# A hybrid decoder block on one core: transposing the raw input, moving the expert-bias loads, and running the last pair of experts by quarters

## Chip, core and metric

One core of a Trainium2 chip runs the whole block in one launch, in float32. The metric is device time in microseconds, the median of several executions. Engines go by the names of the profile: PE is TensorE (PEld its weight loads), DVE is VectorE, ACT is ScalarE, POOL is GpSimd, SP is SyncE, which here only issues DMAs.

## What is computed

```python
h = rms_norm(x, norm1_gain)                        # x: (1, 256, 1024)
proj = h @ w_in                                    # 1024 x 5632
u_ssm, q, k, v, g_ssm, g_attn = split(proj)
y = s5_ssm(u_ssm, ...)                             # 32 groups, 64 states, a scan over 256 tokens
ssm_out = gelu(y) * sigmoid(gelu(y) @ w_glu + b_glu)
attn_out = diff_attention(q, k, v, ...)            # 8 heads, causal, q and k normed
merged = sigmoid(g_ssm) * (ssm_out @ w_proj_ssm) + sigmoid(g_attn) * (attn_out @ w_proj_attn)
x = x + merged @ w_out
h2 = rms_norm(x, norm2_gain)
# top 4 of 32 experts; h2 @ w1 + b1, clamped SwiGLU, @ w2 + b2, weighted by the gates
out = x + moe_ffn(h2, w_router, b_router, w1, b1, w2, b2)
```

The norm's scale of a token is one number per row of x, so it can be applied behind the product with w_in as well as ahead of it.

## The kernel before

**Layout.** 256 tokens stand as two tiles of 128 rows (tt). x_acc holds x. hT holds the normed input transposed, 8 tiles of 128 features by 256 tokens. ring has 16 slots of 1 MB for the weights that pass through. PSUM is bank[0] to bank[3] (bank01, bank23), t_bank, y_bank and pair (two banks).

**The start.** SP loads x (line 424), then rows of gains and biases (prow_loads, 13 small loads shared between SP and ACT) and the first weight piece. ACT and DVE sum the squares of x (L616, L866), ACT takes the root (L619), DVE the reciprocal x_rs (L869) and scales x into h_tok (L871). PE transposes h_tok (L1389) into four banks and, after the second, prow and g2_row into t_bank (L1395, L1396). DVE copies that to pcol, a column for each gain or bias, and to g2_col (L877, L878), and DVE and ACT evict the transposed input to hT with norm1's gain (L883, L624).

**The front.** in_piece (L1430) multiplies hT by pieces of w_in, two pieces to a chunk of 512 columns: chunk 0 is u, the next ones v, q and k, and the last four the gates. SP streams the pieces through four slots, each when an earlier piece is used (stream_piece). ssm_matrices (L1398) transposes the S5 matrices b and c after chunk 0, before DVE builds the powers of the transition. ACT evicts u, v and the gates; for q and k it squares (L689), and DVE multiplies by the reciprocal norms (norm_qk, L953). DVE runs one state tile of the scan in a slot of PE's loop (state_tile), read from bu_banks that PE fills (inputs, L1462). Heads of the attention run among the gate pieces, then the projections, w_out, the second norm, the router, ranks and the first gather (L1638).

**The experts.** They run in 16 pairs. For a pair PE puts the biases into four banks (first_bias, L1653, from b1_all, which b1_load fills with four DMAs), adds w1's eight steps k (L1740), transposes the activation, multiplies by w2 in two halves m (L1779) and combines the result of the pair before into x_acc. ring slots come free as w1 and w2 are used; SP waits for w1_used and w2_used and loads the next pair (load_block). DVE clamps and multiplies (L1259 and on), ACT takes sigmoids and evicts.

**The last pair** has code of its own on every engine (last_pair, L811, L1323, L1790): w1 in rows for k=6, 7, w2 in halves and rows, the activation in two halves of 512 columns (turn_act, four transposes each), the preload of x_acc into t_bank and y_bank ahead of k=6 (L1815), and the transposes of sel_g that give put between two groups of w2 products (L1847).

**Order.** Every engine's program is a written order with semaphores. On SP the four loads b1_load and one row of w2 stand behind the four w1 loads that wait for the w_out pieces to be used:

```python
for i, (k, x) in zip(range(P_WOUT, N_PIECES), ((7, 0), (6, 1), (7, 1), (6, 0))):
    sp.wait_ge(piece_used, i + 1)
    w1_load(sp, 0, x, k, x, 0)
sp.wait_ge(sout_ready, 1)
b1_load(sp)
```

## Time and profile before

| | us |
|---|---|
| median of 3 runs (1226.27 to 1227.98) | 1226.42 |
| the profiled execution | 1227.16 |
| its span, first to last instruction | 1225.4 |
| PE busy | 1135.9 (93%) |
| DVE busy | 385.5 (31%) |
| ACT busy | 160.5 (13%) |
| POOL busy | 23.4 (2%) |

The kernel moves 441.06 MB, 360 GB/s over the span. A busy share is an average over stages with different limits; a stage's limit is read from the waits in it. The chain of waits follows the work that ended last back to the start, step by step to what released it. Granted clock is the share of TensorE's full clock that the throttle let through (1.00 is 2.4 GHz, 0.50 is 1.2 GHz).

### The profile page before, as it was taken

The page shows a single profiled execution, that of the slowest core. Times are in us where ns is not written, and L with a number is a line of the kernel's source. Part 1 is how long each engine was busy: PE and PEld are TensorE (multiplying, and loading weights), DVE is VectorE, ACT ScalarE, POOL GpSimd, SP SyncE. Part 2 cuts the span into 40 slices and gives each one's busy share as a digit, 9 for nine tenths or more (in the row PEclk, how much of TensorE's full clock was granted, in tenths as well). Part 3 has the DMA queues.
Part 4 walks back from the last instruction along what each step waited for, and adds up shares of the span by engine and source line. Part 5 has one row for each costly group of instructions (what it writes and reads, how often), then busy time and mean ns, then how long its engine had stood idle before and what let it go on. Part 6 is the DMA issues. An engine that isn't in the chain of part 4 may idle for free.

```text
span 1225.4 us, 13150 instructions
## 1 busy us (share of the span) xinstructions
PE 1135.9 (93%) x5115; PEld 476.7 (39%) x5115; DVE 385.5 (31%) x985; ACT 160.5 (13%) x389; POOL 23.4 (2%) x41
## 2 busy tenths in 40 slices
PE   6999998999999999989898989898998989897997
PEld 3444454545344342424233333323242424242432
DVE  6899996213112430303021121202030303030302
ACT  2333445211000010101000000000000000010101
POOL 5200000000000000000000000000000000000000
PEclk9999999999999999999999999999999999999999
DMA  9444336757899999999999999999999999999996
GB/s 289 151 137 133 109 103 234 295 192 250 328 374 429 423 427 427 427 428 428 428 428 428 429 431 428 428 429 428 428 428 429 428 428 428 428 430 429 427 421 248
DMA packets 50884, 441.06 MB, mean 360 GB/s; under 512 B 5141, under 2 KB 5346, under 8 KB 24098
## 3 DMA queue, kind: packets, MB, share of 16 engines
q1 hardware_dynamic: 49498, 439.77, 87.1%
q0 software_dynamic: 592, 0.67, 0.4%
q8 instruction: 22, 0.36, 0.1%
q10 hardware_dynamic: 760, 0.15, 0.1%
q14 instruction: 12, 0.10, 0.0%
HBM read 439.54 MB, written 1.05 MB: 360 GB/s over the span
## 4 chain that ended last, share of the span: by engine, by line
PE 67%; DMA 30%; SPq 1%; ACT 1%; DVE 1%; issue 0%; DVEq 0%; ACTq 0%
DMA ring<-in_w_exp 29%; PE pair L1779 16%; PE bank L1740 14%; PE bank L1426 12%; PE pair L1426 4%; PE t_bank L1696 3%; PE y_bank L1696 2%; PE pair L1712 2%; PE bank L1757 1%; PE pair L1836 1%; PE bank L1616 1%; PE pair L1616 1%; PE bank L1802 1%; PE t_bank L1712 1%; PE y_bank L1712 1%; PE pair L1559 1%
## 5 line engine op out<-in xcount | busy, mean ns | idle before, releaser
L1740 PE MATMUL bank<-ring,zT 128*64 128x512 f32 x1904 | 437.2, 611 | 65.1 <-DMA ring<-in_w_exp 64.8
L1740 PEld LDWEIGHTS bank<-ring,zT 128*64 128x64 f32 x1904 | 141.9, 140 | 358.0 <-issue 303.1
L1259 DVE TENSOR_SCALAR uu<-bank 128x512 f32<-128x512 f32 x30 | 20.8, 692 | 623.7 <-PE bank L1740 623.7
L1779 PE MATMUL pair<-ring,sg 128*64 128x512 f32 x944 | 209.3, 594 | 0.0
L1779 PEld LDWEIGHTS pair<-ring,sg 128*64 128x64 f32 x944 | 68.0, 137 | 134.6 <-issue 134.6
L1426 PE MATMUL bank<-ring,hT 128*128 128x512 f32 x256 | 117.0, 602 | 0.0
L794 ACT ACTIVATE sg<-uu 128x512 f32<-128x512 f32 x30 | 18.9, 630 | 493.7 <-DVE uu L1259 493.7
L1426 PEld LDWEIGHTS bank<-ring,hT 128*128 128x128 f32 x256 | 46.9, 192 | 53.3 <-issue 53.2
L809 ACT COPY sg<-pair 128x512 f32<-128x512 f32 x30 | 17.6, 587 | 193.2 <-PE pair L1779 193.2
L1426 PE MATMUL pair<-ring,hT 128*128 128x512 f32 x96 | 42.5, 595 | 0.0
L1696 PEld LDWEIGHTS t_bank<-sg,qs 128*128 128x128 f32 x240 | 29.4, 196 | 12.2 <-issue 12.2
L1696 PE MATMUL t_bank<-sg,qs 128*128 128x128 f32 x240 | 32.3, 288 | 0.0
L1696 PE MATMUL y_bank<-sg,qs 128*128 128x128 f32 x240 | 30.7, 281 | 0.0
L1802 PE MATMUL bank<-ring,zT 128*64 128x512 f32 x128 | 28.3, 595 | 1.8 <-DMA ring<-in_w_exp 1.8
L1696 PEld LDWEIGHTS y_bank<-sg,qs 128*128 128x128 f32 x240 | 29.4, 196 | 0.0
L1712 PE MATMUL pair<-sg 128*128 128x512 f32 x60 | 28.7, 598 | 0.0
L1426 PE MATMUL bank<-ring,qs 128*128 128x512 f32 x64 | 28.1, 594 | 0.3 <-ACT qs L764 0.3
L1238 DVE TENSOR_TENSOR x_acc<-x_acc,pair 128x1024 f32<-128x1024 f32 x15 | 18.3, 1222 | 30.6 <-PE pair L1712 30.6
L1426 PEld LDWEIGHTS pair<-ring,hT 128*128 128x128 f32 x96 | 17.8, 190 | 21.6 <-issue 21.6
L798 ACT COPY sg<-bank 128x512 f32<-128x512 f32 x30 | 16.1, 588 | 72.6 <-PE bank L1757 72.6
L860 DVE TENSOR_TENSOR tmp<-ring,tmp 128x512 f32<-128x512 f32 x32 | 20.7, 689 | 0.5
L860 DVE TENSOR_TENSOR uu<-uu,sg 128x512 f32<-128x512 f32 x32 | 20.7, 686 | 0.1
(354 smaller groups left out, 875.9 us busy)
## 6 DMA issues: line engine op xcount, KB each, us to landing
ring<-in_w_exp SPq DMA_DIRECT2D x172, 2048.0 KB, 26.3
ring<-in_w_exp SPq DMA_DIRECT2D x34, 1024.0 KB, 9.3
ring<-in_w_in SPq DMA_DIRECT2D x22, 1024.0 KB, 5.2
ring<-in_w_proj_attn SPq DMA_DIRECT2D x4, 1024.0 KB, 9.8
ring<-in_w_out SPq DMA_DIRECT2D x4, 1024.0 KB, 5.1
ring<-in_w_proj_ssm SPq DMA_DIRECT2D x2, 1024.0 KB, 8.7
ring<-in_w_exp SPq DMA_DIRECT2D x4, 512.0 KB, 23.6
x_acc<-in_x SPq DMA_DIRECT2D x1, 1024.0 KB, 5.4
```

The costliest lines, as they stand in the source:

```text
L794: nc.scalar.activation(s_act[:, N * b:N * b + N], g_act[:, N * b:N * b + N], ACT.Sigmoid, scale=1.702).then_inc(sig_ready, 1)
L809: nc.scalar.copy(y_sb[:, N * c:N * c + N], ps_y[:, c, :]).then_inc(y_ready, 1)
L860: return V.tensor_tensor(out, a, b, ALU.mult)
L1238: V.tensor_tensor(acc, acc, pair[:, :, :], ALU.add).then_inc(added, 1)
L1259: V.tensor_scalar(ga, hid[:, :, :, 0], 7.0, None, ALU.min).then_inc(g_ready, 1)
L1426: ins = T.matmul(outs[tt], lhs[:, k0 + k, P * tt:P * tt + P], w_[:, k, :], start=start and k == 0, stop=stop and k == 3)
L1616: ins = T.matmul((pair, bank01)[n][:, tt, :], hT[:, 4 * kh + k, P * tt:P * tt + P], w_[:, k, :], start=(kh == 0 and k == 0), stop=(kh == 1 ...
L1696: ins = T.matmul(ps_xg[b][:, P * k:P * k + P], h2[:, tt, cols], sel[:, tt, :], start=(tt == 0), stop=(tt == 1))
L1712: ins = T.matmul(ps, put[:, tokens], y_sb[:, cols], start=not bias, stop=True)
L1740: ins = T.matmul(hid[n][h, :], xT[:, k, h], w1_piece(i, k, x, odd)[:, N * n:N * n + N], start=False, stop=(k == W1P - 1))
L1779: ins = T.matmul(ps_y[h, c, :], actT[:, f, h], w_, start=(f == 0), stop=(f == KT - 1))
L1802: ins = T.matmul(hid[n][h, :], xT[:, k, h], w1_piece(i, k, x, odd)[:, N * n:N * n + N], start=False, stop=(k == W1P - 1))
```

## The change

Three parts, which touch different stages.

**The start.** PE transposes x_acc itself as soon as x is there. The evictions to hT still apply norm1's gain; x_rs is applied where the products leave PSUM: ACT's evictions of u, v and the gates become activations with a scale, its squares of q and k get the scale, and DVE's product with the reciprocal norms takes a third operand (scalar_tensor_tensor). Of the 13 small loads four (norm1's gain, the two lambdas, log_dt) count for prow_in, all from ACT's queue; nine count for late_in. Their transposes (rows 96 and on of prow, and g2_row) move from the start to ssm_matrices, and ACT copies them (late_ready); sub_gain and the router's scaling on DVE wait for that.

**The bias loads.** b1_load and the w2 row are issued right behind the first w_out piece.

**The last pair.** w1's k=4, 5 come as single rows as well. The preload and the transposes for put go in front of k=4, with put in pair. w1's last step signals each of its four banks; DVE, ACT and PE take the activation in four quarters of 256 columns, with w2 loaded to match (w2_quarter), and the quarters' transposes stand between groups of w2 products.

```diff
-            for row, src in prow_loads[5:9]:
-                sp.dma_start(row, src).then_inc(prow_in, 16)
...
-            for row, src in prow_loads[9:]:
-                sp.dma_start(row, src).then_inc(prow_in, 16)
+            for row, src in prow_loads[5:8] + prow_loads[12:13]:
+                sp.dma_start(row, src).then_inc(late_in, 16)
...
             for i in range(P_WOUT, N_PIECES):
                 stream_piece(i)
+                if i == P_WOUT:
+                    sp.wait_ge(sout_ready, 1)
+                    b1_load(sp)
+                    sp.dma_start(w2_row(0, 0, 0, 1, 0).unsqueeze(1), w2_rows(0, 0)[:, 1:2, :]).then_inc(w2_row_in, 16)
...
-                    if last and kk == W1P // 2 - 1:
+                    if last and kk >= W1P // 4:
+                        first_row_in = (w1_row_in, w1_part_in)[kk - W1P // 4]
                         for j in range(2):
                             for x in range(2):
-                                w1_load(sp, i, es[x], 2 * kk + j, x, odd, w1_in[kk] if j else w1_part_in)
+                                w1_load(sp, i, es[x], 2 * kk + j, x, odd, w1_in[kk] if j else first_row_in)
...
+                            sp.dma_start(w2_piece(i, 0, x, half, odd), w2_quarter(es[x], half)).then_inc(
+                                w2_in[0] if half else w2_part_in[0], 16)
...
-            for row, src in prow_loads[0:5]:
+            for row, src in prow_loads[3:4] + prow_loads[0:3]:
                 act.dma_start(row, src).then_inc(prow_in, 16)
+            for row, src in prow_loads[4:5] + prow_loads[8:12]:
+                act.dma_start(row, src).then_inc(late_in, 16)
...
+            act.wait_ge(late_ps, 1)
+            nc.scalar.copy(pcol[:, BG:P], t_bank[:, BG:P]).then_inc(late_ready, 1)
+            nc.scalar.copy(g2_col[:, :], y_bank[:, 0:KT]).then_inc(late_ready, 1)
...
-                        nc.scalar.copy(u_tok[:, tt, :], ps[:, tt, :]).then_inc(chunk_read, 1)
+                        nc.scalar.activation(u_tok[:, tt, :], ps[:, tt, :], ACT.Identity,
+                                             scale=x_rs[:, tt:tt + 1]).then_inc(chunk_read, 1)
...
-                        nc.scalar.activation(sq[:, tt, :], ps[:, tt, :], ACT.Square).then_inc(qk_sq, 1)
+                        nc.scalar.activation(sq[:, tt, :], ps[:, tt, :], ACT.Square, scale=x_rs[:, tt:tt + 1]).then_inc(qk_sq, 1)
...
+            def turned(i, q):
+                act.wait_ge(*in_last(actT_ps, q_turned, i, q))
+                nc.scalar.copy(actT[:, 2 * q:2 * q + 2, :],
+                               quarter_bank[q][:, 0:S].rearrange("p (f n) -> p f n", f=2)).then_inc(
+                                   in_last(actT_ready, q_actT, i, q)[0], 1)
...
+                nc.scalar.copy(put, pair[:, 0, 0:S]).then_inc(put_ready, 1)
+                for q in range(4):
+                    cols = slice(S * q, S * q + S)
+                    act.wait_ge(*in_last(g_ready, q_g, i, q))
+                    nc.scalar.activation(s_act[:, cols], g_act[:, cols], ACT.Sigmoid,
+                                         scale=1.702).then_inc(in_last(sig_ready, q_sig, i, q)[0], 1)
+                    if q:
+                        turned(i, q - 1)
+                turned(i, 3)
...
+            dve.wait_ge(prow_in, 16 * 4)
+            V.tensor_copy(prow[LDT:LDT + NST, :].rearrange("j (g p) -> j g p", g=2),
+                          ldt2[LDT:LDT + NST, :].unsqueeze(2).to_broadcast([NST, 2, 64])).then_inc(prow_ready, 1)
...
-            step(V.reciprocal(x_rs, x_std))
-            for tt in range(TT):
-                V.tensor_scalar(h_tok[:, tt, :], x_acc[:, tt, :], x_rs[:, tt:tt + 1], None, ALU.mult).then_inc(h_ready, 1)
...
-            V.tensor_copy(pcol[:, :], t_bank[:, 0:P]).then_inc(pcol_ready, 1)
-            V.tensor_copy(g2_col[:, :], t_bank[:, P:P + KT]).then_inc(pcol_ready, 1)
-            dve.wait_ge(pcol_ready, 2)
+            V.tensor_copy(pcol[:, 0:BG], t_bank[:, 0:BG]).then_inc(pcol_ready, 1)
+            dve.wait_ge(pcol_ready, 1)
...
+            dve.wait_ge(x_sq, 1)
+            V.reciprocal(x_rs, x_std).then_inc(h_ready, 1)
...
-                    mul(qn[:, tt, :].rearrange("p (g d) -> p g d", d=64),
-                        chunk_bank(n + 1)[:, tt, :].rearrange("p (g d) -> p g d", d=64),
-                        n_rs[:, 8 * tt:8 * tt + 8].unsqueeze(2).to_broadcast([P, 8, 64])).then_inc(qk_n, 1)
+                    V.scalar_tensor_tensor(qn[:, tt, :].rearrange("p (g d) -> p g d", d=64),
+                                           chunk_bank(n + 1)[:, tt, :].rearrange("p (g d) -> p g d", d=64), x_rs[:, tt:tt + 1],
+                                           n_rs[:, 8 * tt:8 * tt + 8].unsqueeze(2).to_broadcast([P, 8, 64]), ALU.mult,
+                                           ALU.mult).then_inc(qk_n, 1)
...
+            dve.wait_ge(late_ready, 2)
+            mark(V.tensor_scalar(sub_gain, pcol[:, SG:SG + 1], 1.0 - LAMBDA_INIT, None, ALU.mult))
...
+                for q in range(4):
+                    dve.wait_ge(*((q_hid, 1), (hid_ps, i + 1), (q_hid, 2), (w1_used, (i + 1) * W1P))[q])
+                    hid = bank[q].rearrange("p (n w) -> p n w", w=2)
+                    cols = slice(S * q, S * q + S)
+                    ga, ua = g_act[:, cols], u_act[:, cols]
+                    V.tensor_scalar(ga, hid[:, :, 0], 7.0, None, ALU.min).then_inc(in_last(g_ready, q_g, i, q)[0], 1)
+                    V.tensor_scalar(ua, hid[:, :, 1], 7.0, -7.0, ALU.min,
+                                    ALU.max).then_inc(in_last(hid_read, q_read, i, q)[0], 1)
+                    dve.wait_ge(*in_last(g_ready, q_g, i, q))
+                    dve.wait_ge(*in_last(hid_read, q_read, i, q))
+                    V.scalar_tensor_tensor(ua, ua, 1.0, ga, ALU.add,
+                                           ALU.mult).then_inc(in_last(um_ready, q_um, i, q)[0], 1)
+                    dve.wait_ge(*in_last(um_ready, q_um, i, q))
+                    dve.wait_ge(*in_last(sig_ready, q_sig, i, q))
+                    mul(ua, ua, s_act[:, cols]).then_inc(in_last(act_ready, q_act, i, q)[0], 1)
...
-            pe.wait_ge(h_ready, 2)
+            pe.wait_ge(x_in, 16)
             for b in range(4):
                 for k in (2 * b, 2 * b + 1):
                     for tt in range(TT):
                         ins = T.transpose(bank[b][:, S * (k % 2) + P * tt:S * (k % 2) + P * tt + P],
-                                          h_tok[:, tt, P * k:P * k + P], ident[:, :])
+                                          x_acc[:, tt, P * k:P * k + P], ident[:, :])
                 ins.then_inc(hT_ps, 1)
-                if b == 1:
+                if b == 0:
                     pe.wait_ge(prow_ready, 1)
-                    for j in range(2):
-                        T.transpose(t_bank[:, bass.ds(P + j, 4, step=2)], g2_row[:, bass.ds(j, P, step=2)], ident[0:4, 0:4])
-                    T.transpose(t_bank[:, 0:P], prow[:, :], ident[:, :]).then_inc(pcol_ps, 1)
+                    T.transpose(t_bank[:, 0:BG], prow[0:BG, :], ident[0:BG, 0:BG]).then_inc(pcol_ps, 1)
...
+                pe.wait_ge(late_in, 16 * 9)
+                pe.wait_ge(pcol_ready, 1)
+                T.transpose(t_bank[:, 96:P], prow[96:P, :], ident[96:P, 96:P])
+                for j in range(2):
+                    ins = T.transpose(y_bank[:, bass.ds(j, 4, step=2)], g2_row[:, bass.ds(j, P, step=2)], ident[0:4, 0:4])
+                ins.then_inc(late_ps, 1)
...
-                    if k == W1P - 2:
+                    if k == W1P // 2:
                         pe.wait_ge(added, 2 * i)
                         for tt in range(TT):
                             T.matmul(ps_xg[tt][:, :], ident[:, :], x_acc[:, tt, 0:N], start=True, stop=False)
+                        pe.wait_ge(selg_ready, 4 * i + 4)
+                        for tt in range(TT):
+                            ins = T.transpose(pair[:, 0, P * tt:P * tt + P], sel_g[:, tt, :], ident[:, :])
+                        ins.then_inc(put_ps, 1)
+                        pe.wait_ge(w1_row_in, 32)
+                    elif k == W1P - 2:
                         pe.wait_ge(w1_part_in, 64)
-                    elif k % 2 == 0:
+                    elif k % 2 == 0 or k == W1P // 2 + 1:
                         pe.wait_ge(w1_in[k // 2], i * 32 + 64)
                     w1_products(k, range(4)).then_inc(w1_used, 1)
                 pe.wait_ge(w1_in[W1P // 2 - 1], i * 32 + 64)
-                w1_products(W1P - 1, (0, 1)).then_inc(hid_ps, 1)
-                w1_products(W1P - 1, (2, 3)).then_inc(w1_used, 1)
-
-                def turn_act(m):
-                    pe.wait_ge(act_ready, 2 * i + m + 1)
-                    pe.wait_ge(hid_read, 2 * i + m + 1)
-                    for f in range(4):
-                        cols = bass.ds(N * m + f, P, step=4)
-                        ins = T.transpose(ps_act[:, m, P * f:P * f + P], u_act[:, cols], ident[:, :])
-                    ins.then_inc(actT_ps, 1)
+                w1_products(W1P - 1, (0,)).then_inc(q_hid, 1)
+                w1_products(W1P - 1, (1,)).then_inc(hid_ps, 1)
+                w1_products(W1P - 1, (2,)).then_inc(q_hid, 1)
+                w1_products(W1P - 1, (3,)).then_inc(w1_used, 1)
+
+                def turn_act(q):
+                    pe.wait_ge(*in_last(act_ready, q_act, i, q))
+                    pe.wait_ge(*in_last(hid_read, q_read, i, q))
+                    for j in range(2):
+                        cols = bass.ds(S * q + j, P, step=2)
+                        ins = T.transpose(quarter_bank[q][:, P * j:P * j + P], u_act[:, cols], ident[:, :])
+                    ins.then_inc(in_last(actT_ps, q_turned, i, q)[0], 1)
...
                 turn_act(0)
-                pe.wait_ge(actT_ready, 2 * i + 1)
+                pe.wait_ge(*in_last(actT_ready, q_actT, i, 0))
+                pe.wait_ge(put_ready, i + 1)
                 pe.wait_ge(w2_part_in[0], 32)
-                for c in range(2):
-                    w2_products(c, (0, 1))
+                w2_products(0, (0, 1))
                 turn_act(1)
-                pe.wait_ge(selg_ready, 4 * i + 4)
-                for tt in range(TT):
-                    ins = T.transpose(ps_put[:, P * tt:P * tt + P], sel_g[:, tt, :], ident[:, :])
-                ins.then_inc(put_ps, 1)
+                w2_products(1, (0, 1))
+                turn_act(2)
+                pe.wait_ge(*in_last(actT_ready, q_actT, i, 1))
                 pe.wait_ge(w2_in[0], i * 32 + 64)
                 w2_products(0, (2, 3))
+                turn_act(3)
                 w2_products(1, (2, 3)).then_inc(w2_used, 1)
-                pe.wait_ge(actT_ready, 2 * i + 2)
+                pe.wait_ge(*in_last(actT_ready, q_actT, i, 2))
                 pe.wait_ge(w2_part_in[1], 32)
                 for c in range(2):
                     w2_products(c, (4, 5))
+                pe.wait_ge(*in_last(actT_ready, q_actT, i, 3))
```

## Rows read from the trace of the kernel before

**Rows 1.** The page, 40 slices of 30.6 us: DMA busy share in tenths.

```profile
DMA  9444336757899999999999999999999999999996
```

**Rows 2.** Chain of waits in order of time: start us, us, what.

```profile
0.80 5.40 DMA x_acc<-in_x
6.34 1.22 DVE sg L866
...
9.87 1.94 PE bank L1389 x8
11.81 0.33 PE t_bank L1395 x2
...
14.25 14.74 PE bank L1426 x32
...
67.21 0.87 PE bank L1448 x8
...
206.03 1.07 ACT sg L716 x2
...
296.81 5.49 DMA mats<-in_b_exp
...
307.08 13.88 PE bank L1740 x64
...
355.10 1.04 PE bank L1653 x16
...
463.02 23.79 DMA ring<-in_w_exp
...
1206.61 10.45 PE pair L1836 x48
```

**Rows 3.** Windows: stretch, length, engines' busy us, granted clock, DMA share, GB/s.

```profile
355.00:360.00 5.00, 5.00 (x38) 1.59 (x38) 0.00 (x0) 0.59 (x1) 0.00 (x0) 1.00 0.80 275
```

**Rows 4.** Timeline of the start: start, us, engine, line, operation, tiles, [idle before].

```profile
2.39 0.60 ACTq L613 DMA_DIRECT2D prow<-in_norm_gain  x1
...
10.07 0.32 DVE L874 COPY prow<-ldt 16x128 f32<-16x128 f32 x1 [0.34 <-DMA g_row<-in_norm_gain]
```

**Rows 5.** Queues, 3.4 to 6 us: packets, MB, share; issues: KB, landing.

```profile
q10 hardware_dynamic: 120, 0.02, 4.6%
...
ring<-in_ssm_c_im ACTq DMA_DIRECT2D x8, 16.0 KB, 6.4
```

**Rows 6.** ACT by line to 310 us: count, busy, mean ns, idle before.

```profile
L716 ACT COPY sg<-bank 128x512 f32<-128x512 f32 x8 | 4.3, 589 | 3.1 <-PE bank L1426 3.1
...
L645 ACT ACTIVATE ring<-pair,pcol 128x512 f32<-128x512 f32 x4 | 2.5, 684 | 11.0 <-PE pair L1448 11.0
```

**Rows 7.** Timeline, 299 to 302 us.

```profile
299.06 1.11 PE L1638 MATMUL y_bank<-sg,qs 128*128 128x128 f32 x8
...
300.36 0.39 PE L1630 MATMUL pair<-route,before 128*128 128x32 f32 x2
...
301.31 0.42 DVE L1181 TENSOR_SCALAR sg<-iota,route 128x64 f32<-128x64 f32 x2
```

**Rows 8.** Windows, 303 to 304 us, columns as in rows 3.

```profile
303.00:304.00 1.00, 1.00 (x16) 0.12 (x1) 0.00 (x0) 0.00 (x0) 0.00 (x0) 0.50 1.08 442
```

**Rows 9.** Timeline of the last pair.

```profile
1183.03 7.09 PE L1802 MATMUL bank<-ring,zT 128*64 128x512 f32 x32 [1.84 <-DMA ring<-in_w_exp]
...
1191.96 7.09 PE L1802 MATMUL bank<-ring,zT 128*64 128x512 f32 x32
...
1198.85 0.69 DVE L1341 SCALAR_TENSOR_TENSOR uu<-uu 128x512 f32<-128x512 f32 x1
```

**Rows 10.** DMA queue in the window 1212 to 1213 us.

```profile
q1 hardware_dynamic: 8, 0.02, 6.1%
```

**Rows 11.** Timeline, 65 to 69 us.

```profile
65.71 1.29 DVE L860 TENSOR_TENSOR tmp<-ring,y_bank 128x512 f32<-128x512 f32 x2
...
68.01 0.48 PE L1462 MATMUL bank<-uu,mats 32*128 32x256 f32 x1
```

74 lines of the change are left out of this document (28 added, 46 removed).

## The prediction

> **What bounds the kernel now.** I read the page's slices first. The DMA line splits the span: from 3 to 8 tenths in most of the first third, then 9 in every slice up to the last but one [rows 1]. So there is a front, in which something other than DMA sets the pace, and a stream, in which the weights do. The chain of waits, in order of time, says what paces each part [rows 2]. It runs from x's load over the norm on VectorE to the first transposes (9.87 us) and the first products (14.25), stays on TensorE to 206, crosses the b_exp load at 296.81, and goes on TensorE to 462. From 463.02 on, each pair of experts waits for its weights (this row stands for twelve like it). The last such wait ends at 1183.03 [rows 9]; from there the chain is TensorE's again.
>
> The last stretch in which the DMA engines have room is 355 to 360 us, at 0.80 [rows 3]. What they carry after it is fixed, and the requests ahead of it wait for ring slots that TensorE frees. So a microsecond taken out of TensorE's path ahead of 360 us moves the whole stream by one, and a microsecond behind 1183.03 counts by itself. One inside the stream would count nothing.
>
> **Part 1, the start.** Now: x is there at 6.20 (0.80 + 5.40); square, root, reciprocal and scaling follow. TensorE starts at 9.87 and has 4.38 us of work to 14.25: 16 input transposes, two of g2_row (0.33) and one of prow [rows 2]. After: TensorE waits for x alone and starts at about 6.25. The two g2_row transposes leave this place, so products start at 6.25 + 4.38 - 0.33 = 10.30, 3.95 us earlier.
>
> This needs four conditions. (a) The prow rows: VectorE takes up the prow copy at 10.07, held by the last of thirteen loads [rows 4]. It will wait for four, all on ScalarE's queue. That queue (q10) moves its 120 packets between 3.4 and 6 us [rows 5], with a fifth load behind the fourth, issued at 2.39 [rows 4]; so I take 5.8 as their arrival and 6.1 as the end of the copy. The prow transpose wants it at 7.3. (b) VectorE's sum of squares (1.22 from 6.34 on, as now [rows 2]) is over at 7.6, ahead of the pcol copy at 7.8. (c) The evictions to hT of the first two banks, by the lengths that they have now, end at 8.9 on VectorE and 9.5 on ScalarE, ahead of 10.3. (d) The first weight piece is queued right behind x, earlier than now.
>
> Paid back: the transposes of g2_row and of prow's last rows now come between chunk 0 and the S5 matrices. Their price lies between 0.2 (three small ones at the higher clock) and 0.5 (three at the 0.165 that one of the g2_row pair takes now [rows 2]); I take 0.4, nearer to the row. The two small ScalarE copies that release them run beside the eight b transposes. VectorE gets a wait for late_ready there, the router scaling and the powers behind it; it stands some 0.5 us, but comes to that point 4 us earlier than now, so it loses nothing against TensorE. ScalarE's five further load issues end at about 5, ahead of x.
>
> The row scale moves into the evictions: 14 copies become activations scaled from a tile. A copy of this size takes 589 ns, such an activation 684 [rows 6], so +0.1 each, beside TensorE's work except for the last gate chunk, whose two copies are on the chain at 206.03 [rows 2]: 0.2. VectorE's eight q and k products become scalar_tensor_tensor; such an instruction of that size takes 0.69 in SBUF [rows 9], which I take for today's time as well, with 0.06 allowed for PSUM. **Sum of part 1: 3.95 - 0.4 - 0.2 = 3.35 us.**
>
> The clock weighs on this part. Eight transposes take 1.94 us at the start and 0.87 at 67 us [rows 2], so the start runs at the lower level (1.2 GHz), though the page prints a full one. The same work now begins 3.6 us earlier; where in it the rise to 2.4 GHz falls is open by about 0.9 us either way.
>
> The Trainium skill (TensorE: Matmul & The Clock Gate, What's actually happening) says that the throttled state is the default and activity releases it. By that the earlier start brings its slow stretch along, and the sum stays 3.35; the two transpose times agree.
>
> **Part 2, the bias loads.** Now the four b_exp loads stand on SP behind the last w1 piece, whose slot comes free near 295; the last is issued at 296.81 and lands at 302.30 [rows 2]. TensorE is done with the ranks at 300.75 [rows 7] and idles 1.6 us. The granted clock falls to 0.50 at 303 [rows 8], and the first block starts at 307.08 [rows 2]. After: the loads go out behind the first w_out piece, before the w_out products. Their wait for sout_ready is free there, as that piece's own wait already covers a product which needed it; SP makes five issues ahead of the next w_out piece, and 0.75 MB more go through a queue that is not full. Then the bias runs from 300.75 to 301.79 (1.04 at full clock [rows 2]), as the selection is ready at 301.73 [rows 7]. The gather behind it, sixteen products, takes twice the 1.11 us of eight of the first half [rows 7] less a little overlap, 2.1, so the block starts at 303.9: **3.2 us**, half of it the wait, half the clock. If the clock falls anyway, 1.6 in all.
>
> **Part 3, the last pair.** TensorE waits 1.84 us for the pair load of k=4, 5, up to 1183.03, so it was done with k=3 at 1181.2 [rows 9]. By single rows the k=4 half lands half a load earlier, near 1178, and nothing waits. The preload (1.9, between the two rows) and the put transposes (0.45) move in front of k=4: 1181.2 + 1.9 + 0.45 + 4 x 3.55 = 1197.75 for the end of w1, against 1191.96 + 7.09 = 1199.05 [rows 9]. The added and selg_ready waits that stand there were met long before.
>
> Then the activation. Now TensorE idles twice, for VectorE and for ScalarE. By quarters the first chain starts at 1195.3, after one bank. Its four VectorE steps take about 0.42 each (half of 0.69 [rows 9] and a fixed part), so the quarters end at 1197.0, 1198.6, 1200.3 and 1202.0, each ahead of its transposes. TensorE: transposes at 1197.75, one eviction, products from 1198.75. The 64 products and three further pairs of transposes end near 1214.2. But the last weight packets come between 1212 and 1213 [rows 10], rows instead of pairs cost some 0.15, and eight products (1.77) follow them, so not before 1214.7. Now it is 1217.06 (1206.61 + 10.45 [rows 2]). **2.35 us**, the bound then being the stream itself. k=4 alone would give 1.3.
>
> **Sum.** 3.35 + 3.2 + 2.35 = 8.9 us. The profiled execution took 1227.16 us, its span 1225.4; less 8.9 it is 1218.3. The median of the runs shown is 0.74 below it: 1217.5.
>
> **The rivals.**
> B, the clock falls behind 300 us all the same, since the router work there is thin. For: it fell after thin work and 1.6 us of idling. Against: 1.84 us of idling ahead of 1183.03 brought no fall, and here the idling goes. 1.6 less: 1219.1.
> C, the four prow rows are seen late. For: x's 1 MB is on the same DMA engines, and ScalarE's c_im loads need 6.4 us in full traffic [rows 5]. From the issue at 2.39 that is 8.8, the products would start at 12.2, and the start would give 1.5. Against: the q10 packets. 1219.4; with B, 1221.0.
> The Trainium skill (DMA: Bandwidth & Descriptors, Queues, rings and completion order) holds that a semaphore increment lands only after every earlier write of its DMA engine, across queues. By that the rows wait for x's writes, to 6.2; ahead of 7.3 this changes nothing, and only a wait for the first weight piece too would make C.
> D, the last weights come later than I read, and the tail gives 1.3: 1218.5.
> E, VectorE becomes the bound of the front. It ends its read of bu at 67.0, TensorE goes on at 68.0 [rows 11]: 1.0 us of slack for each norm, of which the scaled squares take 0.2. At 1.1 us for the new instruction it is used up; at 1.6, four norms cost 4 x (2 x 0.91 + 0.2 - 1.0) = 4.1: 1221.6.
> F, the slower side, by that mechanism: the scale, the broadcast operand and PSUM together make the instruction dear. From 2.5 us each it eats the whole gain and 0.2% more, 3.6 times the 0.69 of rows 9. At 2.8: 4 x (2 x 2.11 + 0.2 - 1.0) = 13.7, 1231.
> G, the change doesn't do what it says: the stream is as good as full from the twelfth slice on, nothing ahead of it counts, and the tail alone is left: 1224.1. For: the 9 of that slice [rows 1]. Against: the 0.80 behind it [rows 3], and that TensorE waits for no weights until 463.
>
> **How the numbers follow.** Forecast 0.45, B 0.20, C 0.12, B with C 0.05, D 0.06, E 0.02, G 0.06, F 0.04. The likeliest is 1217.5. The range takes in the 0.9 us of clock and 0.4 of small terms below it (1216.2), and B with C above it (1221.5); E, G and F are left out, 0.12. A measurement of this kernel can tell 0.2%, 2.5 us, from no change. All but G and F are faster by more: 0.90; G is the same: 0.06; F is slower: 0.04.
>
> **What would show it.** The first transposes at 6.2 to 6.4 and the first products near 10.3 (12.2 for C); no wait ahead of the bias products and a full granted clock between 300 and 304 (0.50 for B); the first stall on the expert weights some 6.5 us ahead of 463; no idling behind k=3; the first quarter's transposes within 0.1 us of the end of w1, and w2's last products waiting for the last rows by at most 0.5 us. VectorE's q and k products at about 0.7 us speak against E and F. I am wrong if TensorE waits for pcol at the start, or if the stall behind 450 us doesn't move by what the front gained.

## The result and the profile after

The changed kernel's median was 1221.4 us (1219.71 to 1222.15) beside 1227.95 for the kernel before on the same chip: ratio 0.9949, interval [0.9936, 0.9963]. That is 6.3 us less (4.5 to 7.9); 8.9 had been forecast (1217.5 from the median then shown). The profiled execution took 1221.4 us, its span 1219.7, against 1227.16 and 1225.4.

The chain of waits of the changed kernel, in order of time, answers to [rows 2] and [rows 9]:

```profile
2.49 5.19 DMA ldt<-in_log_dt
8.56 2.52 PE bank L1417 x12
11.08 13.73 PE bank L1458 x32
...
202.35 1.27 ACT sg L742 x2
...
208.05 9.08 PE pair L1591 x32
...
219.21 14.00 PE bank L1458 x32
...
298.29 1.04 PE bank L1685 x16
...
301.53 13.88 PE bank L1772 x64
...
457.47 24.09 DMA ring<-in_w_exp
...
1127.65 8.47 PE bank L1772 x32
...
1179.43 13.88 PE bank L1834 x64
...
1201.19 8.73 PE pair L1876 x40
...
1211.84 1.73 PE pair L1908 x4
```

The lines of the same chain of the kernel before that are needed beside [rows 2]:

```profile
210.85 8.73 PE pair L1559 x32
...
221.66 14.00 PE bank L1426 x32
...
1218.97 1.73 PE pair L1867 x4
```

Products start at 11.08 (14.25 before), and the gain is 3.68 at 202.35 (206.03), then 2.45 at 219.21 (221.66), 5.55 at the first block (301.53, 307.08) and the same 5.55 at the first stall on the expert weights (457.47, 463.02). At the last product it is 7.13 (1213.57, 1220.70), at the end of the span 5.7, since the output took 6.1 us behind that product and 4.7 before.

The start, in the timeline (columns as in [rows 4]):

```profile
5.90 1.09 PE L1417 MATMUL bank<-ident,x_acc 128*128 128x128 f32 x4 [5.90 <-DMA x_acc<-in_x]
7.78 0.29 DVE L898 COPY prow<-ldt 16x128 f32<-16x128 f32 x1 [6.83 <-DMA ldt<-in_log_dt]
8.10 1.23 DVE L901 CUSTOM_DVE_ANT_0 sg<-x_acc 128x1024 f32<-128x1024 f32 x1
8.13 0.44 PE L1422 MATMUL t_bank<-ident,prow 104*128 104x104 f32 x1 [1.14 <-DVE prow L898]
9.25 0.26 DVE L904 COPY pcol<-t_bank 128x104 f32<-128x104 f32 x1
```

TensorE idles 1.14 us for log_dt's copy, and the sum of squares, which was to be over by 7.6, stands ahead of the pcol copy. The prediction had named a wait of TensorE for pcol as a sign of being wrong; the wait came one step ahead of that. Around the attention's end and behind 300 us, the windows (columns as in [rows 3]):

```profile
206.00:207.00 1.00, 0.60 (x3) 0.60 (x4) 0.98 (x1) 0.35 (x1) 0.00 (x0) 0.50 1.05 387
...
300.00:304.00 4.00, 4.00 (x26) 2.26 (x26) 2.15 (x9) 0.00 (x0) 0.00 (x0) 1.00 0.46 192
```

The clock is full from 300 to 304, where [rows 8] had 0.50. Behind 202 it falls to the lower level (1.2 GHz), after TensorE has waited for ScalarE. The new instructions, grouped by line (count, busy, mean ns):

```profile
L980 DVE SCALAR_TENSOR_TENSOR qs<-bank,stat 128x512 f32<-128x512 f32 x4 | 2.8, 747 | 0.1
...
L742 ACT ACTIVATE sg<-bank,stat 128x512 f32<-128x512 f32 x8 | 5.1, 684 | 3.1 <-PE bank L1458 3.1
```

Both prices came as forecast (0.75 and 0.68). The last pair, in the timeline:

```profile
1179.36 13.95 PE L1834 MATMUL bank<-ring,zT 128*64 128x512 f32 x64
1193.24 0.51 PE L1869 MATMUL bank<-ident,uu 128*128 128x128 f32 x2
1194.21 1.94 PE L1876 MATMUL pair<-ring,sg 128*64 128x512 f32 x8 [0.46 <-ACT sg L840]
```

No idling ahead of k=4, no wait at the end of w1, one eviction of 0.46: the order works as planned. The last 40 records of w2's products follow without a wait (8.73 in the chain).

### The profile page after: what moved, and what is told of

Same layout as the page of the kernel before. It is cut to its first block, busy times and chain, and to the rows that moved or that the text cites. A ratio compares the mean times of both kernels' runs of the same rounds, so it can differ in the third digit from the quotient of the medians.

```text
span 1219.7 us, 13175 instructions
## 1 busy us (share of the span) xinstructions
PE 1136.5 (93%) x5116; PEld 476.6 (39%) x5116; DVE 385.1 (32%) x990; ACT 163.7 (13%) x395; POOL 23.2 (2%) x41
## 4 chain that ended last, share of the span: by engine, by line
PE 70%; DMA 28%; ACT 1%; SPq 0%; issue 0%; DVE 0%; ACTq 0%; DVEq 0%
DMA ring<-in_w_exp 27%; PE pair L1811 17%; PE bank L1772 14%; PE bank L1458 11%; PE pair L1458 4%; PE t_bank L1728 3%; PE y_bank L1728 2%; PE bank L1834 2%; PE pair L1744 2%; PE pair L1876 1%; PE bank L1789 1%; PE bank L1648 1%; PE pair L1648 1%; PE t_bank L1744 1%; PE y_bank L1744 1%; PE pair L1591 1%
## 5 line engine op out<-in xcount | busy, mean ns | idle before, releaser
L1728 PEld LDWEIGHTS t_bank<-sg,qs 128*128 128x128 f32 x240 | 29.4, 196 | 12.2 <-issue 12.2
L1268 DVE TENSOR_TENSOR x_acc<-x_acc,pair 128x1024 f32<-128x1024 f32 x15 | 18.3, 1221 | 30.6 <-PE pair L1744 30.6
L892 DVE TENSOR_TENSOR uu<-uu,sg 128x512 f32<-128x512 f32 (+1 forms) x34 | 21.0, 655 | 0.4 <-ACT sg L851 0.3
```

What stands on the lines that cost most here:

```text
L892: return V.tensor_tensor(out, a, b, ALU.mult)
L1268: V.tensor_tensor(acc, acc, pair[:, :, :], ALU.add).then_inc(added, 1)
L1728: ins = T.matmul(ps_xg[b][:, P * k:P * k + P], h2[:, tt, cols], sel[:, tt, :], start=(tt == 0), stop=(tt == 1))
```

## Experiments

Theory T, formed on the first two traces: each part pays about what its steps say, and the shortfall lies in the places where TensorE's clock falls (behind 202 and 1127 us) and in the output writes. Its rivals: the parts hinder each other or the stream swallows the front's gain; the prow rows are the whole of it; or the execution that the sum was made against was not a typical one.

All times below are medians beside the kernel before on the same chip (1226.80, 1226.44, 1227.17 and 1226.54 in the four groups); a ratio stands with its interval.

### The parts one by one

**The changed kernel again** (e1_after_again), with no edit. 

> The changed kernel once more, beside its three parts on the same chip. Theory T (the parts each pay about what their steps say, and the shortfall lies in the places where TensorE's granted clock falls, and in how long the last output writes take): 5.0 to 7.5 us below the kernel before. If the 5.4 us of the output writes behind the last add (4.0 before) were an accident of one execution, this profile shows 4.0 to 4.5 there. Rival A (one execution was slow, the change is worth the 8.9 predicted): 8 us or more below.

Measured: 1220.46, ratio 0.9946 [0.9933, 0.9959], 6.3 us. Its profile repeats the first: products at 11.14, stall at 457.97. The output took 5.7 us here and the shortfall is the same; two later profiles of the changed kernel with added products show outputs of 4.6 us.

**The start alone** (e1_start_only), added to the kernel before:

```diff
-            pe.wait_ge(h_ready, 2)
+            pe.wait_ge(x_in, 16)
...
-                        nc.scalar.copy(u_tok[:, tt, :], ps[:, tt, :]).then_inc(chunk_read, 1)
+                        nc.scalar.activation(u_tok[:, tt, :], ps[:, tt, :], ACT.Identity,
+                                             scale=x_rs[:, tt:tt + 1]).then_inc(chunk_read, 1)
...
```

> Only the start (unscaled transposes, late loads, scale in the evictions). Theory T: products start near 11.1 us, the fall of the clock behind 200 us comes on other work than before and takes 0.5 to 1.0 back; the first stall on expert weights moves by 2.0 to 2.8 us, the time by 2.0 to 3.3. Rival G (nothing ahead of the stream counts): within 0.5 us of before. Rival P (the parts hinder each other, this one alone gives what was predicted): 3.3 or more.

Measured: 1225.25, ratio 0.9988 [0.9979, 0.9997]: 1.5 us, less than theory T wanted and less than half of the 3.35 forecast. Its chain:

```profile
298.73 1.12 PE bank L1664 x16
...
457.87 24.40 DMA ring<-in_w_exp
...
1196.98 5.11 PE pair L1847 x16
```

The bias wait is there as in the kernel before, but the clock did not fall behind it (1.12 for the 16 bias products, 1.61 in the kernel before's chain). It fell in the last pair instead: 5.11 for 16 products that took 3.65 there (granted 0.64 and 0.51 between 1196 and 1200). The stall came 3.6 us earlier than the kernel before's mean of four (461.5, below), more than the 2.0 to 2.8 expected, and 1.4 of that is this clock and not the start.

**The bias loads alone** (e1_bias_only):

```diff
             for i in range(P_WOUT, N_PIECES):
                 stream_piece(i)
+                if i == P_WOUT:
+                    sp.wait_ge(sout_ready, 1)
+                    b1_load(sp)
...
```

> Only the bias loads and the w2 row moved behind the first w_out piece. Theory T: the idling ahead of the bias products (1.6) and the slow clock behind it both go, 2.8 to 3.4 us off the first stall on expert weights and off the time. Rival B (the clock falls behind 300 us anyway): 1.3 to 1.9. Rival G: within 0.5.

Measured: 1224.45, 0.9979 [0.997, 0.9988]: 2.4 us by the medians, 2.6 by the ratio, a little under the 2.8 to 3.4 expected and above rival B's 1.9. No wait ahead of the bias products, stall at 458.98.

**The last pair alone** (e1_pair_only):

```diff
-                for b in range(2):
+                for q in range(4):
...
-                    if last and kk == W1P // 2 - 1:
+                    if last and kk >= W1P // 4:
...
```

> Only the last pair by quarters. Nothing ahead of it has moved, so the clock at its start is that of the kernel before: if the fall of the clock at k=0 of the last pair in the changed kernel comes from the shifted places (theory T), it isn't here, its first 32 products take 7.1 us and not 8.5, and the time goes down by 1.5 to 2.6, less what the output writes add (up to 1.4). Rival Q (the new order of the last pair itself brings the clock down there): the 32 products take 8.5 here too and the gain is under 1.0.

Measured: 1224.33, 0.9985 [0.9976, 0.9995]: 2.5 us by the medians, 1.8 by the ratio. The first 32 products behind the last stall take 7.09, so the fall of the clock at 1127 is not the new order's doing. The three parts' medians (1.55, 2.35, 2.47) add to 6.4, the whole gave 6.3. Each is known to some 1.1 us either way; within that they do not hinder each other, and what the front gains is not swallowed.

### The clock, and the rows of prow

**The wait at 202 filled** (e2_hold206), with seven products whose results nobody reads:

```diff
+            pe.wait_ge(bu_read, NST)
+            for _ in range(2):
+                T.matmul(y_bank[:, :], ident[:, :], x_acc[:, 0, 0:N], start=True, stop=True)
             mix(HEADS - 1)
+            for _ in range(5):
+                T.matmul(y_bank[:, :], ident[:, :], x_acc[:, 0, 0:N], start=True, stop=True)
             values(HEADS - 1)
```

> The changed kernel with seven products of no use (identity by a slice of x, 128x512, 0.43 us each) in TensorE's two waits between 202 and 206 us. Theory T (the granted clock falls behind these waits, and that took 0.9 us or more of the start's gain): the clock stays full from 202 to 215, the 32 products of L1591 (9.08 and 9.24 us in the two profiles) take under 7.5, and the first stall on expert weights comes 1.5 to 3.0 us earlier; the time goes down by 1.0 to 3.0. Rival (the fall there comes whatever TensorE does, or the stream swallows it): 9.1 still, or an earlier stall with the time unchanged within 0.4.

Measured: 1220.74, 0.9955 [0.9941, 0.9969]: nothing gained in the time. The fillers were too long, 0.86 us each and not 0.43: five made TensorE late.

```profile
204.40 4.29 PE y_bank L1589 x10
...
209.36 6.92 PE pair L1596 x32
...
456.63 23.70 DMA ring<-in_w_exp
```

The 32 products ran at the full clock (6.92), and the stall still came 0.8 and 1.3 earlier than in the changed kernel's two profiles.

**The same in the kernel before** (e2_before_hold206). 

> The kernel before with the same seven products at the same place. If the fall of the clock there cost the kernel before as much as the changed one, this gains as much as the changed kernel does by it, and the fall explains no shortfall; theory T, by the profiles (8.73 us for the 32 products before, 9.08 to 9.24 after), says 0.5 to 1.5 us, about 1 less than in the changed kernel.

Measured: 1225.82, 1.0 [0.9988, 1.0013], stall at 460.06. With the same oversized fillers it tells little.

**The wait at 1127 filled** (e2_hold1127):

```diff
+                    if isinstance(i, int) and i == NB - 2 and k in (4, 6):
+                        pe.wait_ge(added, 2 * i - 2)
+                        for _ in range(5):
+                            T.matmul(y_bank[:, :], ident[:, :], h2[:, 0, 0:N], start=True, stop=True)
```

> The changed kernel with five products of no use (0.43 us each) in each of the two last waits for w1 of the block ahead of the last pair. Theory T: the clock stays full behind that stall, its 32 products (8.47 and 8.52 us in the two profiles) take 7.1, and what is behind comes 1.4 us earlier until the last weights bound it: 0.4 to 1.4 us less time. Rival (the last weights bound the tail anyway): the products are faster and the time is the same within 0.3.

Measured: 1223.6, 0.9977 [0.9964, 0.999], some 3 us worse than the changed kernel. Five fillers took 4.49 in waits of 2.6 to 2.8, twice. The granted clock stayed at 1.00 from 1126 to 1134 us (0.50 from 1128 to 1130 in the changed kernel's first profile), so the fillers hold it, but they are too long. Counted from the first stall, TensorE is done with the last pair's k=3 3.7 us later than in e3_hold206 below (721.90 and 718.16), and with its last product 2.4 later (758.17 and 755.75): most of the lateness is paid.

**The prow transpose one bank later** (e2_prow), the sum of squares first:

```diff
-                if b == 0:
+                if b == 1:
                     pe.wait_ge(prow_ready, 1)
...
```

> The changed kernel with the prow transpose behind the second bank of transposes in place of the first, and VectorE's sum of squares ahead of its copy of log_dt. The step that missed at the start, by the profile: TensorE waited 1.14 us for log_dt's copy, and the sum of squares (1.23) stood ahead of the pcol copy. Theory T: the wait shrinks to 0.2 to 0.4 us and the products start at 10.2 to 10.5 in place of 11.1; the time goes down by 0.6 to 0.9 if nothing else shifts. Rival (the evictions to hT, or the first weight piece, were as late as the prow rows): the products start at 10.9 or later, and nothing is gained.

Measured: 1220.08, 0.9947 [0.9933, 0.996]: the time of the changed kernel. The products start where the forecast had them; the second line is of the timeline, the wait that is left:

```profile
10.28 14.80 PE bank L1458 x32
```

```profile
8.14 0.43 PE L1422 MATMUL t_bank<-ident,prow 104*128 104x104 f32 x1 [0.28 <-DVE prow L901]
```

But these 32 products took 14.80 and not 13.73, so the chunk ended at 25.08, as late as without the edit (24.81, 25.15). In the timeline the first three took 2.56 us, and 1.46 in the changed kernel's first profile: the slow stretch reached into the products here.

### Fillers that fit, and all together

**Three fillers at 202** (e3_hold206), one and two, as in the diff above. 

> The changed kernel with three products of no use in TensorE's two waits between 202 and 206 us, one in the first and two in the second. Each takes 0.86 us (five took 4.29 in the run with seven, which made TensorE late by some 2.3 us there), so these fit the waits (0.97 and 2.6). By the reading of ten profiles so far (the time is the first stall on the weights, 749.4 to 749.9 us of stream, 6.0 to 6.5 from the last weight packet to the last product, 4.7 or 5.7 to 6.2 for the output, and 1.75 outside): the clock stays full behind 206, the 32 products take 6.9, the first stall comes at 454.8 to 455.6, and the median 1.5 to 2.5 us below the changed kernel's 1220.5 to 1221.4. Rival (two fillers are too few and the clock falls still): the stall at 456.5 or later, the time as the changed kernel's.

Measured: 1219.59, 0.9943 [0.9929, 0.9956]. Clock and chain:

```profile
206.00:207.00 1.00, 0.94 (x3) 0.11 (x1) 0.00 (x0) 0.99 (x2) 0.00 (x0) 1.00 1.06 391
```

```profile
11.12 15.09 PE bank L1458 x32
...
208.73 7.15 PE pair L1596 x32
...
456.22 23.80 DMA ring<-in_w_exp
```

No fall. The stretch from the last gate evictions to the attention's outputs shrinks from 16.86 and 17.02 to 14.21 us. The stall gained 1.3 to 1.8 and not 2 to 3; this execution had the slow stretch at its start (15.09). The time is below the changed kernel's by the medians (1221.4, 1220.46), but not told apart by the ratios (0.9949, 0.9946), where 1.5 to 2.5 us had been expected.

**The start's clock brought up** (e3_front), with the prow edit and the three fillers:

```diff
+            pe.wait_ge(pool_step, 1)
+            for _ in range(6):
+                T.matmul(pair[:, 0, 0:P], ones[:, :], ones[:, :], start=True, stop=True)
             pe.wait_ge(consts, 1)
             pe.wait_ge(x_in, 16)
```

> The same, with the prow transpose behind the second bank and the sum of squares first, and with six products of no use (ones by ones, 128x128) on TensorE while x is loaded, to bring the clock up earlier. The transposes of x then run in part at the upper level, products start at 9.5 to 10.2 (bound by log_dt's landing at 7.7) and none of them at the lower one. First stall at 453.3 to 454.5; the time 2.5 to 4.0 below the changed kernel's. Rival (the clock rises no earlier): products from 10.2 on and 1 us of them at the lower level, stall at 454.5 to 455.5.

Measured: 1217.36, 0.9927 [0.9914, 0.9941], 9.0 us by the ratio.

```profile
9.86 13.99 PE bank L1461 x32
...
453.86 24.27 DMA ring<-in_w_exp
```

The chunk ends at 23.85, 1.0 to 1.3 ahead of the changed kernel's, and the stall moves from 457.5 and 458.0 to 453.9. The second eight transposes took 1.41 us where e2_prow's took 1.92, so part of this is the clock; the 32 products still took 13.99.

**The first weight piece behind SP's rows** (e3_front_sp):

```diff
-            stream_piece(0)
             for row, src in prow_loads[5:8] + prow_loads[12:13]:
                 sp.dma_start(row, src).then_inc(late_in, 16)
+            stream_piece(0)
```

> As e3_front, with the first weight piece on SP behind its four row loads (as in the kernel before) in place of ahead of them. This tells why the four rows landed at 7.7 where 5.8 was predicted: if it is the first weight piece that they share the DMA engines with, log_dt lands by 6.8 and the products start at 8.6 to 9.3; if it is the extra loads on ScalarE's own queue or x itself, it lands at 7.5 or later and nothing is gained against e3_front (or some tenths lost, if the piece itself comes late).

Measured: 1216.88, 0.9921 [0.9907, 0.9935]; the interval holds e3_front's too. ScalarE's queue between 5 and 6 us, in the changed kernel and then here:

```profile
q10 hardware_dynamic: 35, 0.01, 4.1%
```

```profile
q10 hardware_dynamic: 90, 0.02, 8.6%
```

The rows go sooner when the piece is behind SP's rows: 106 of this queue's 128 packets by 6 us, and 51 in the changed kernel, with the same nine loads on the queue. But x itself landed at 6.54 in this execution (5.80 in e3_front), the products started at 10.49 (8.6 to 9.3 had been expected), and VectorE took up log_dt only when it was free, so the landing cannot be read to 6.8.

**Fillers ahead of the last pair too** (e3_front_1127), two in each wait, on top of e3_front. 

> As e3_front, with two products of no use (0.86 us each) in each of the two last waits for w1 ahead of the last pair (2.6 to 2.8 us; five of them made TensorE 3.6 us late). No fall of the clock behind that stall; last product 6.0 to 6.4 us behind the last weight packet. As the last weights bound the tail where the clock doesn't fall (6.0 to 6.4 in the three profiles without a fall), this is worth 0 to 0.5 us against e3_front.

Measured: 1217.17, 0.9922 [0.9908, 0.9936]: no difference to e3_front, as expected.

### The base, and the tail

**The kernel before, two more executions** (e4_before_a, e4_before_b). 

> The kernel before once more, for its profile alone. The sum of the prediction was made against one execution, with the first stall on the weights at 463.0 us and 4.7 us from its last product to the end; two other profiles with the same front have the stall at 461.2 and (with products of no use) 460.1, and 11 of 14 profiles so far end 5.6 to 6.2 us behind the last product. Theory T (the execution shown had a slow front and a short end, which cancel in its time): stall at 460.5 to 462.5, end 5.6 to 6.2 us behind the last product. Rival (the kernel before always stalls at 463 and ends in 4.7): both as in the profile shown.

> The same once more: a second execution to show the spread. The same expectation.

Measured: 1225.08 and 1228.78. The first two lines below are of the first execution, the others of the second.

```profile
13.76 13.75 PE bank L1426 x32
...
459.68 25.08 DMA ring<-in_w_exp
```

```profile
13.40 14.00 PE bank L1426 x32
...
209.96 8.98 PE pair L1559 x32
...
462.15 23.90 DMA ring<-in_w_exp
```

The stall moves by 2.5 us between two executions of one kernel; the first lies below the 460.5 expected. The output took 5.8 and 6.1 us, as expected; over all profiles of this study 15 have 5.6 to 6.2 and three, among them the one that the forecast stood on, 4.6 to 4.7.

**The kernel before with the three fillers** (e4_before_hold206), at the same place (the diff above). 

> The kernel before with the three products of no use that fit the waits at 204 to 208 us (the changed kernel with them: stall at 456.2 against 457.5 and 458.0). If the fall of the clock there takes more from the changed kernel than from the one before, this gains less: theory T, by 8.73 us for the 32 products before, 9.08 and 9.24 after and 6.9 to 7.2 without a fall, says a stall 1.0 to 2.0 us earlier than the mean of the looks at the kernel before, and a time 0.7 to 2.0 us below it. If it gains 2 us or more, the fall cost both the same, and explains no part of the shortfall.

Measured: 1224.73, 0.9986 [0.9976, 0.9995], 1.8 us by the medians; stall at 458.50 against a mean of 461.5 in four profiles with that front (463.02, 461.21, 459.68, 462.15), 3.0 earlier. In the changed kernel the same fillers gave 1.4 (456.22 against a mean of 457.6). But 1.3 of the 3.0 lies behind the attention, where the clock did not fall at the bias loads in this execution. The stretch that the fillers act on, from the last gate evictions to the products behind the attention, shrinks from 15.32 to 16.57 us to 14.01 in the kernel before and from 15.51 to 17.02 to 14.21 in the changed one, in the mean by some 1.7 and 2. So whether the fall takes more from the changed kernel, as theory T has it, these runs do not settle: the difference is well inside the spread.

**All together** (e4_best), with w2's third quarter in single rows as well:

```diff
-                    for x in range(2):
-                        sp.dma_start(w2_piece(i, 1, x, 0, odd), w2_quarter(es[x], 2)).then_inc(w2_part_in[1], 16)
+                    for j in range(2):
+                        for x in range(2):
+                            sp.dma_start(w2_piece(i, 1, x, 0, odd)[:, j:j + 1, :],
+                                         w2_quarter(es[x], 2)[:, j:j + 1, :]).then_inc(w2_part_in[1] if j else w2_third_in, 16)
...
```

> All together: earlier clock, prow behind the second bank, the first weight piece behind SP's rows, the waits at 202 to 206 and ahead of the last pair filled, and the third quarter of w2 in single rows as the fourth is. In four profiles without a fall of the clock in the last pair the last 32 records of w2's products start as soon as the third quarter has landed (TensorE idles 0.9 to 1.6 us for it), and not at the fourth quarter's last row. If that landing bounds the tail, single rows take the last product from 6.2 to 6.0 us behind the last weight packet, the bound by that last packet (0.46 to be seen, 1.94 of products, 3.63 behind). Time 9.5 to 11 us below the kernel before. Rival (more and smaller loads slow the end of the stream): 6.2 or more, the time as e3_front_sp's or above.

Measured: 1217.88, 0.9932 [0.9919, 0.9945]; not told apart from e3_front_sp, and nothing gained in the time, where 9.5 to 11 us below the kernel before had been expected (8.7 by the medians). The chains of e1_pair_only and then of this kernel show what the tail waits for:

```profile
1206.06 7.09 PE pair L1864 x32
...
1215.07 1.73 PE pair L1896 x4
```

```profile
1204.35 1.94 PE pair L1891 x8
...
1208.20 1.73 PE pair L1926 x4
```

With the quarter in one load, 32 records of products start at its landing; in rows, eight start at the last row's. The bound moves as expected, but by a tenth of a microsecond at most, which the time does not show. At the start this profile has the price of moving the first weight piece:

```profile
10.01 1.52 PE L1464 MATMUL bank<-ring,hT 128*128 128x512 f32 x3 [0.94 <-DMA ring<-in_w_in]
```

The products now wait 0.94 us for that piece. The versions with e3_front's edits are the fastest: e3_front, e3_front_sp and e3_front_1127 lie 2.3 to 3.4 us below the changed kernel by the ratios, though the ends of the intervals still overlap a little.

## Why the forecast was too large

The chain splits the time at points that every profile has. Stretches of unchanged code differ by up to 3 us between executions, so means stand here (us; the number of profiles in brackets). The first three rows are cumulative and take the profiles with the same whole front; the fourth takes before it four of the seven profiles that have its code. The sum takes the last four stretches.

| | before | after | gain | forecast |
|---|---|---|---|---|
| first products start | 13.79 (5: 13.40 to 14.25) | 11.08 (4: 10.97 to 11.14) | 2.71 | 3.95 |
| last gate evictions | 204.99 (5) | 202.83 (4) | 2.16 | 3.55 |
| products behind the attention (the 14.00 row) | 220.67 (5: 219.87 to 221.66) | 219.10 (4: 218.38 to 219.70) | 1.57 | 3.35 |
| from there to the first block | 84.92 (4: 83.87 to 85.42) | 82.33 (3) | 2.59 | 3.2 |
| first block to first stall | 155.94 in each | 155.94 in each | 0 | 0 |
| first stall to last product | 758.05 (7: 757.45 to 759.21) | 756.13 (6: 755.59 to 756.80) | 1.92 | 2.35 |
| sum | | | 6.08 | 8.9 |

The sum agrees with the 6.3 to 6.6 by medians and ratios; with all seven profiles the fourth row is 84.35 before, and the sum 5.5. The measured 1221.4 us lies within the forecast's range, at the edge that B with C had set. B did not happen and C only in part, so that it lies there is luck. Point by point:

**What held.** The stream: a microsecond ahead of it moved it by one (155.94 in all 18 profiles, and G is out). VectorE's and ScalarE's new prices (E and F are out), and the scaled evictions' 0.2: with the clock held, the stretch at 202 is 14.01 in the kernel before and 14.21 in the changed one. The late transposes: chunk 0's end to the next chunk went from 1.75 to 2.24, 0.5 for 0.4. No idling behind k=3, no wait at w1's end, and no fall of the clock at 300 (B is out). The last weight packets of the changed kernel come between 1206 and 1208 us, about as far ahead of the 1212 to 1213 before as the stall is, so D's reason is out too.

**Part 1 failed, 1.6 us in place of 3.35.** Condition (a) is the step that missed: "so I take 5.8 as their arrival and 6.1 as the end of the copy". The copy ended at 8.07, TensorE idled 1.14, and condition (b) fell with it: the sum of squares ran behind the copy, from 8.10 on. This wait is nearly all of the first row's shortfall. With x seen at 5.90, the forecast's 4.05 us of work and 1.14 of waiting give 11.09, and 11.08 was measured; over the four profiles the wait is 0.96 to 1.14 and the row misses 1.24. x took 5.40 us to land in the execution that the sum was made against, 4.92 to 5.07 in six others with the same order of loads, and about as little in the changed kernel; this moves both starts and is no gain. So it is luck that e2_prow, with 0.28 of the wait left, starts at 10.28 where 10.30 had been forecast: its x was seen at 5.91, ahead of the forecast's 6.25.

Condition (d), the weight piece queued right behind x, was taken as help. The runs point to it as the cause: it shares the DMA engines with the rows, 35 row packets in a microsecond where 90 go when the piece is behind SP's rows. The landing itself could not be read in that run, so this is argued from the packets. The Trainium skill (DMA: Bandwidth & Descriptors, Queues, rings and completion order) says that a DMA engine goes round the queues that have work; the two rows agree. So C was right that the rows are seen late for other traffic on the same engines, but it named x, and it had the start at 12.2: the rows came 1.9 us behind x and 0.9 ahead of the piece (issued at 1.29, landed 7.3 later).

Of the rest of part 1, 0.15 went between the first products and the last gate evictions (0.55 in place of 0.4), and 0.4 between 202.8 and 219.1, where the clock falls in both kernels and costs 1.3 to 2.6 in the one and 1.3 to 2.8 in the other. Whether it is chance that the changed kernel's mean is the worse stays open: the spread is larger than the difference.

**The clock of the start** was put at 0.9 either way; it also decides whether an earlier start pays. e2_prow started 0.8 earlier and ended its chunk no earlier; with that edit and TensorE busy ahead of x the chunk ended at 23.8 to 24.4 in four profiles. The Trainium skill (TensorE: Matmul & The Clock Gate, What's actually happening) says that where the change of level falls differs from run to run of one kernel. The same 32 products took 13.73, 14.01, 14.76 and 15.09 us in four of the profiles with the changed kernel's start.

**Part 2 was half right.** The wait went. But its clock half is only there in some executions: the stretch to the first block is 85.2 to 85.4 in three profiles where the bias loads were late, and 83.5 to 83.9 in four. The granted clock between 303 and 304 us is 0.50 in the three and 1.00 in the four. So the part is worth 2.9 in the one case and 1.3 in the other, 2.6 in the mean of the table and 2.0 in that of all seven; 3.2 had been forecast, with the fall in the kernel before taken as given.

**Part 3 was mis-sized**, 1.9 for 2.35. The bound was named, the stream itself, but not the size: "rows instead of pairs cost some 0.15, and eight products (1.77) follow them". The step that missed is the eight products behind the last weights. In six of the eleven profiles with the new order, what is waited for is the third quarter's load, with 32 records behind it (7.09 us). Where it was the last row (e2_prow), eight products started at 1207.76 and took 1.94, while the last weight packets came between 1207 and 1208. In the changed kernel's own two profiles nothing is waited for: TensorE, late by the fall of the clock at 1127 (8.47 and 8.52 for 7.09), goes from the activation to the end by itself. The fall at 1127 cost little beyond: with it this stretch took 756.1 and 756.2, without it 755.6 to 756.8.

**The base.** The terms were subtracted from one execution whose first stall came 1.5 us later than the mean of four (463.02, 461.5) and whose output was 1.1 shorter than in most. The two nearly cancel in its time, so it looked like the median. The short output is why the two profiled executions are only 5.7 us apart; the fall of the clock at 303, which part 2 counted on, is what the sum took from this one execution and the mean has only in part.

When the rows would land without the piece beside them, and what sets the output's two lengths, stays open; no run isolates them.

## What to carry to other kernels

Before subtracting a gain from a profiled execution, ask which of its stretches another execution of the same code would repeat: a load, a change of clock level or an output's landing can each be 0.5 to 1.5 us off, and two that cancel make the execution look typical. A small load whose consumer has just moved earlier must be judged by what is now queued beside it, the change's own large transfers too; and a large transfer that is moved back for it may become the next wait. Where TensorE idles a few microseconds ahead of a PE-bound stretch, it is worth trying fillers that fit into the wait; what they overrun makes TensorE late.

## What the runs showed that was not expected

- TensorE's clock followed products that nobody reads: with three of them the granted clock stayed at 1.00 through a wait of 2.6 us and the 32 products behind took 7.15 us where they took 9.08; with six on a tile of ones, begun at 3.06 us, the first chunk ended 0.7 to 1.3 us earlier than with the prow edit alone.
- A float32 product of 128x512 against 128 rows takes 0.86 us and leaves two records of 0.43; the fillers sized by one record were twice too long.
- From the first block to the first stall all 18 profiles agree to 0.01 us (155.94), while the front ahead of it varies by 3 us: what varies between executions sits where the clock's level changes and in the first load.
- The same last output writes ended 4.6 to 4.7 us behind the last product in three profiles and 5.6 to 6.2 in fifteen, with no relation to the change.
